# Making the lower parts of the weights in two instructions per unit, with waits by half unit

## The diff under test

GpSimd makes `w_lo` of a unit in two instructions of four tiles each, and each raises the semaphore. TensorE waits for the half that holds its tile, where it waited for the unit. A landing buffer is released after the second half.

```diff
+            def await_weights(u, half):
+                if 2 * u + half > begun[0]:
+                    begun[0] = 2 * u + half
+                    pe.wait_ge(*unit_lo.at(begun[0] + 1))
+
             def tile(u, q, k, rhs, parts, banks, first, last, at=0):
 
-                if u > begun[0]:
-                    pe.wait_ge(*unit_lo.at(u + 1))
-                    begun[0] = u
+                await_weights(u, q // (UT // 2))
...
                     for j in range(4):
                         u = UNIT[name] + 4 * g + j
-                        pe.wait_ge(*unit_lo.at(u + 1))
-                        begun[0] = u
                         for kk in range(2):
+                            await_weights(u, kk)
...
                         if half == 0:
-                            pe.wait_ge(*unit_lo.at(u + 1))
-                            begun[0] = u
+                            await_weights(u, 1)
...
-                while unit_lo.n < min(n, UNITS):
-                    u = unit_lo.n
+                while unit_lo.n < 2 * min(n, UNITS):
+                    u = unit_lo.n // 2
                     pool.wait_ge(*unit_hi.at(u + 1))
-                    pool.tensor_tensor(w_lo[:, u % RING, :], w_land[:, u % LAND, :], w_hi[:, u % RING, :].bitcast(F32),
-                                       ALU.subtract).then_inc(*unit_lo.up())
+                    for half in (slice(0, UT * P // 2), slice(UT * P // 2, UT * P)):
+                        pool.tensor_tensor(w_lo[:, u % RING, half], w_land[:, u % LAND, half], w_hi[:, u % RING, half].bitcast(F32),
+                                           ALU.subtract).then_inc(*unit_lo.up())
...
                 if u >= LAND:
-                    sp.wait_ge(*unit_lo.at(u - LAND + 1))
+                    sp.wait_ge(*unit_lo.at(2 * (u - LAND + 1)))
```

## The program it belongs to

```python
def first_block(...):
    mem_n = rms_norm(mem, mem_norm_gain)
    for layer in range(2):
        hn = rms_norm(x, g[0])
        y = mlstm_mixer(hn, ...) if layer % 2 == 0 else stick_breaking_mixer(hn, ...)
        x = x + rms_norm(y, g[1])
        y = memory_cross_attention(rms_norm(x, g[2]), mem_n, xa_w_q[layer], xa_w_kv[layer], xa_w_o[layer])
        x = x + rms_norm(y, g[3])
        y = swiglu_ffn(rms_norm(x, g[4]), ffn_w_gate_up[layer], ffn_w_down[layer])
        x = x + rms_norm(y, g[5])
    return x
# second_block: HGRN2 and pooling mixer, then a gated feed-forward with a short convolution
```

## Baseline

| what | value |
|---|---|
| median of three runs | 2667.19 us |
| profiled execution | 2664.14 us, span 2662.8 us |
| mean granted clock of TensorE | 0.956 |
| PE busy | 2458.0 us (92%) |
| DVE busy | 1018.1 us (38%) |
| ACT busy | 918.6 us (34%) |
| POOL busy | 1009.0 us (38%), of which `w_lo` 954.6 us in 384 instructions |
| chain that ended last | PE 81%, DVE 12%, ACT 5%, issue 2%, POOL 0% |

### Its profile

How to read it: one execution, slowest core, us unless ns; L and a number is a source line. 1 busy time by engine, 2 the same in 40 slices (tenths; PEclk the granted TensorE clock), 3 DMA queues, 4 the chain that set the end, 5 groups by cost and what they waited for, 6 DMA issues and landing times.

```text
span 2662.8 us, 30534 instructions
## 1 busy us (share of the span) xinstructions
PE 2458.0 (92%) x12812; PEld 2050.3 (77%) x12812; DVE 1018.1 (38%) x1501; ACT 918.6 (34%) x1256; POOL 1009.0 (38%) x431
## 2 busy tenths in 40 slices
PE   7986988999999898989788999998988998899998
PEld 5754765888888886668667888887978998799886
DVE  3235623532210511444434522204566443744402
ACT  4222432332222523664323422224434323422222
POOL 5321551354444342005513444443433433344452
PEclk9987998999999998989899999998999999899999
DMA  4210230132223121002312222232200222122232
GB/s 149 82 45 32 96 125 25 64 103 95 96 103 103 64 103 56 1 1 101 123 46 72 80 95 95 98 105 82 88 33 31 97 80 80 64 96 96 95 104 80
DMA packets 64009, 211.57 MB, mean 79 GB/s; under 512 B 8832, under 2 KB 13056, under 8 KB 63872
## 3 DMA queue, kind: packets, MB, share of 16 engines
q1 hardware_dynamic: 59120, 206.20, 22.6%
q10 hardware_dynamic: 4752, 3.42, 0.4%
HBM read 207.49 MB, written 2.10 MB: 79 GB/s over the span
## 4 chain that ended last, share of the span: by engine, by line
PE 81%; DVE 12%; ACT 5%; issue 2%; DMA 0%; POOL 0%; ACTq 0%; SPq 0%; DVEq 0%
PE ps L387 65%; PE ps L494 4%; DVE x L1342 3%; PE ps L622 1%; DVE arena L1340 1%; PE ps L697 1%; PE ps L602 1%; PE ps L559 1%; PE ps L673 1%; DVE y_ffn L1340 1%; DVE u_lo L1330 1%; PE ps L683 1%; PE ps L737 1%; PE ps L685 1%; PE ps L771 0%
## 5 line engine op out<-in xcount | busy, mean ns | idle before, releaser
L1881 POOL TENSOR_TENSOR w_lo<-w_land,w_hi 128x1024 fp32r<-128x1024 f32 x384 | 954.6, 2489 | 1482.3 <-ACT w_hi L865 1482.3
L387 PE MATMUL ps<-u_hi,w_hi 128*128 128x512 f32 (+3 forms) x2560 | 831.2, 351 | 76.9 <-DVE u_lo L1330 34.2
L387 PE MATMUL ps<-u_lo,w_hi 128*128 128x512 f32 (+3 forms) x2560 | 826.1, 349 | 0.0
L387 PE MATMUL ps<-u_hi,w_lo 128*128 128x512 f32 (+3 forms) x2560 | 822.4, 348 | 0.0
L387 PEld LDWEIGHTS ps<-u_hi,w_hi 128*128 128x128 f32 x2560 | 465.9, 192 | 156.0 <-DVE u_lo L1330 39.2
L865 ACT ACTIVATE w_hi<-w_land 128x1024 fp32r<-128x1024 f32 x384 | 402.7, 1051 | 450.6 <-PE ps L387 309.7
L387 PEld LDWEIGHTS ps<-u_lo,w_hi 128*128 128x128 f32 x2560 | 463.9, 192 | 61.2
L387 PEld LDWEIGHTS ps<-u_hi,w_lo 128*128 128x128 f32 x2560 | 463.9, 192 | 60.1
L387 PE MATMUL ps<-hid_hi,w_hi 128*128 128x512 f32 (+1 forms) x594 | 220.2, 371 | 0.0
L387 PE MATMUL ps<-hid_lo,w_hi 128*128 128x512 f32 (+1 forms) x594 | 219.7, 370 | 0.0
L387 PE MATMUL ps<-hid_hi,w_lo 128*128 128x512 f32 (+1 forms) x594 | 219.4, 369 | 0.0
(11 more groups left out here) (288 smaller groups left out, 2882.3 us busy)
## 6 DMA issues: line engine op xcount, KB each, us to landing
w_land<-in_units SPq DMA_DIRECT2D x384, 512.0 KB, 3.2
x<-in_xT SPq DMA_DIRECT2D x4, 528.0 KB, 7.2
arena<-in_memT ACTq DMA_DIRECT2D x2, 1024.0 KB, 5.5
outT<-x SPq DMA_DIRECT2D x16, 128.0 KB, 1.7
consts<-in_consts SPq DMA_DIRECT2D x1, 448.0 KB, 8.5
arena<-in_masks ACTq DMA_DIRECT2D x1, 448.0 KB, 3.4
arena<-in_consts ACTq DMA_DIRECT2D x1, 296.0 KB, 3.8
arena<-in_consts ACTq DMA_DIRECT2D x1, 256.0 KB
```

The costliest lines, as they stand in the source:

```text
L387: ins = pe.matmul(ps[:, bank, at:at + c1 - c0], w, rhs(k, c0, c1)[which], start=first and h == 0, stop=last and h == 2)
L1881: pool.tensor_tensor(w_lo[:, u % RING, :], w_land[:, u % LAND, :], w_hi[:, u % RING, :].bitcast(F32), ALU.subtract).then_inc(*unit_lo.up())
```

## Forecast, written ahead of the run

The prediction took TensorE to bound the kernel nearly everywhere. Ten adds (10 us), three others (about 3 us) and the start (1 to 2 us), less about 1 us for landing buffers, gave about 13 us less: 2654 us, range 2643 to 2666.

## Timing with the edit

About level: a run takes 0.37% less time than it did.

| | before | after |
|---|---|---|
| median, nine runs each | 2667.19 us | 2658.66 us |
| lowest and highest | 2664.31, 2673.80 us | 2652.66, 2660.25 us |
| ratio, with its 95% interval | | 0.9963 [0.9954, 0.9971] |
| span of the profiled execution | 2662.8 us | 2658.6 us |

The change made the kernel 8.5 us faster by the medians. By the ratio it is 0.37%, with an interval of 0.29 to 0.46%. The two profiled executions lie only 4.2 us apart, so the medians give the size of the gain and the traces where it lies.

What follows compares the result with a forecast made beforehand.

Steps and rivals of the forecast that it cites:

- TensorE's waits are the echo of a slower loop.: Cross-attentions: TensorE's waits for `w_lo` echo the loop on the chain; mostly the same time, so not added again.
- The add ends 1.0 us earlier.: VectorE's add to `x` should end after GpSimd's first half plus its own time, some 1.0 us earlier.
- Ten such adds: 10 us.: Chain: ten adds to `x` delayed by GpSimd, five from 320 us and five from 1270 us, 10 us gained.
- Three similar adds elsewhere, about 3 us, and 1 to 2 us at the start, less 1 us for later landing buffers.: Outside the ten: three adds gain about 3 us, the start 1 to 2 us; later-released landing buffers cost about 1 us.
- 384 more waits on TensorE should cost little.: TensorE: the 384 added waits are already met and should cost little; no size given.

## Afterwards

### Why the prediction was right, and which of its terms was off

The prediction was 2654 us, a gain of about 13 us; the kernel took 2658.66 us, 8.5 us less than the 2667.19 us before. Direction and range held, and the mechanism that carried most of the sum is the main cause: **VectorE's instructions with two SBUF operands and GpSimd's making of `w_lo` exclude each other, and two GpSimd instructions in place of one give VectorE an earlier turn.** With the halves put only on 40 of the 384 units (the keys, the values and half of the queries of the two cross-attentions), the kernel was 7.1 us faster; with them on all other units 1.3 us, which is within its uncertainty. In the first part of each cross-attention stands a loop of eight adds to `x`; ScalarE makes the next activations and the next `w_hi` after each add, and GpSimd the `w_lo` from it, which the next add then meets.

**"TensorE's waits are the echo of a slower loop."** This held, and decides what the change is. Its code lets TensorE start on half a unit, and its waits for `w_lo` fell by 7.5 us, just short of the 8.5 us gained. With the split kept and TensorE made to wait for whole units again, these waits came back to 20.5 us and the kernel still took 2656.34 us, a ratio to before of 0.9962 against 0.9963. The finer wait is worth nothing that was measured: TensorE only waited in the shadow of that loop.

**"The add ends 1.0 us earlier."** It did: its duration in the loop fell from 2.71 to 1.64 us, the half GpSimd instruction and its own work. The Trainium skill, page "SBUF — State Buffer", section "SBUF: two separate sides", calls the port pair that these two engines share "an exclusive lock, not a bandwidth split", which the one that starts first has for its whole instruction and which a VectorE instruction needs when it has two SBUF inputs; the trace agrees, with 2.71, 1.64 and 1.10 us for the same add against `w_lo` made in one, two and four instructions per unit, and with 0.69 us, undelayed, for an instruction that reads PSUM while GpSimd is at work. Before the change no VectorE instruction ran wholly inside one that makes `w_lo` but 62 that read PSUM.

**"Ten such adds: 10 us."** This is the term that was mis-sized: it measured 3.7 us. It took each microsecond off an add for a microsecond off the loop. The second half, put off behind the add, falls on the next VectorE instruction: `u_lo` takes 1.77 us in place of 0.74 us, so VectorE's next product with the gain starts 0.25 us after GpSimd's next first half, where it would have started 0.05 us before it. The product then waits for the first half (1.57 us) and the add for the second. The periods became 4.66 and 5.82 us in turn where the five of them had been 5.64 to 5.78 us, and two in five have the full 1.1 us. That gave 1.9 us in the first layer and 1.8 us in the second.

The loops gave more than that, by a term that the sum did not have. One period earlier in each loop the product itself had waited for a whole GpSimd instruction (2.54 us, then 1.44 us), and this period fell from 7.05 to 5.84 us. From the first add's end to the eighth's the loop took 37.4 us before and 34.3 us after, in either layer, so the two loops gave 6.1 us by the traces; the kernel with halves only there gained 7.1 us by the medians. Without that period the gain would have been nearer 6 us than 8.5 us.

With `w_lo` made in four instructions per unit this give-back is nearly gone: the last five periods were 4.56 us each, and the kernel took 2642.16 us, 24.4 us less than before. GpSimd's time on `w_lo` rose from 954.6 us to 1172.1 us at the same time. A finer cut of the same work, not less of it, is what pays. Of the 16.5 us between halves and quarters the two loops hold 9.5 us and the other stretches of adds 3.0 us; the rest is not explained, and the granted clock, 0.964 in place of 0.956, may be part of it.

**"Three similar adds elsewhere, about 3 us, and 1 to 2 us at the start, less 1 us for later landing buffers."** Too high: with the halves on all the units but those 40, the kernel was 1.3 us faster. The count was wrong too, as the chain before the change has seven such adds outside the two loops, not three. They took 2.44 to 2.50 us, and the give-back took nearly all that they lost: where an add fell from 2.44 to 1.37 us, the `u_lo` behind it rose from 0.47 to 1.48 us. The five stretches in which they stand gained 1.3 us together. The start gave some 0.6 us. The chain of waits after the change, start and duration:

```profile
27.36 5.25 POOL w_lo L1883 x4
32.63 3.40 DMA w_land<-in_units
```

Counted from its first matmul, TensorE came to its 51st 2.1 us earlier, on a half unit, and by the 99th had only 0.6 us of that left, since the next unit waits for a landing buffer that comes free with the second half. In the kernel before these two steps took 4.93 and 3.20 us. The half is early and the refill is not.

**"384 more waits on TensorE should cost little."** No cost was measured: with TensorE waiting by whole units the time was 2656.34 us, against 2658.66 us with the finer waits, and the ratios to before are equal. In the traces, from 560 to 870 us, where TensorE runs the first feed-forward without idling, matmuls start 0.23 us apart before and after the change alike, also at the places where a wait was added.

### What to carry to other kernels

When two engines exclude each other, the length of the longest instruction of the one off the path sets the wait of the one on it: cut that instruction finer, and look at what the next piece will fall on: that instruction may give back what the first one gained. A wait that a change removes is no measure of its gain; put the wait back with the rest of the change kept, and see whether the time moves. An instruction that is stretched in the trace (2.71 us in one place, 0.69 us in another, same shape) is the sign to look for, and the busy share of the engine that stretches it doesn't show it.

### What the runs showed of the hardware that was not expected

Cutting GpSimd's instruction costs little. Undisturbed, a unit took 2.40 us in one instruction, 2.54 us in two and 2.82 us in four, about 0.14 us for each further one (by the profiler's spans, from the start of a unit's first instruction to the end of its last).

Where both engines had instructions ready, they took turns at the instruction boundaries. In the kernel with four instructions per unit, GpSimd ran 32 of them without a pause, from just after the second add of the loop on (its timeline):

```profile
313.00 34.03 POOL L1884 TENSOR_TENSOR w_lo<-w_land,w_hi 128x256 fp32r<-128x256 f32 x32 [1.71 <-ACT w_hi L866]
```

Every VectorE instruction of the loop with two SBUF operands still got in, and none up to the last add waited as long as half a microsecond (1.10 and 0.97 against an undisturbed 0.69 us, 0.89 against 0.74, 1.22 against 0.74).

The traces of single executions also carry a scatter that the change doesn't explain. In the mLSTM stage 16 matmuls with four rows took 8.92 us in the profiled execution before the change and 11.79 us after it (TensorE's timeline, before and after):

```profile
160.50 8.92 PE L535 MATMUL ps<-arena 4*128 4x512 f32 x16
```

```profile
160.26 11.79 PE L537 MATMUL ps<-arena 4*128 4x512 f32 x16
```

TensorE was busy throughout in either. In the stretch from 160 to 164 us the granted clock was 1.00 before and 0.82 after, so TensorE fell from its higher level, 2.4 GHz, to the lower, 1.2 GHz, earlier within the same work. In the kernel with halves only in 40 units of the cross-attentions, and so with none in this stage, they took 10.73 us: the halves are not needed for it. That is 2.9 us in one place, and a reason to read the size of the gain from the medians and not from two profiles.
